# Fast-product units for most of the down projection of two SwiGLU blocks

**Profiler page.** How to read it: one execution, slowest core, us unless ns; L and a number is a source line. 1 busy time by engine, 2 the same in 40 slices (tenths; PEclk the granted TensorE clock), 3 DMA queues, 4 the chain that set the end, 5 groups by cost and what they waited for, 6 DMA issues and landing times.

```text
span 1079.7 us, 20865 instructions
## 1 busy us (share of the span) xinstructions
PE 1055.2 (98%) x8731; PEld 1048.1 (97%) x8731; DVE 693.6 (64%) x1019; ACT 438.0 (41%) x658; POOL 526.0 (49%) x311
## 2 busy tenths in 40 slices
PE   8999999999999999999999999999999999999996
PEld 7999999999999999999999999988999999999996
DVE  6999921288856865732624336889995026886476
ACT  4555532155553343332322324446555113555234
POOL 4355654255658254754553556225566433556321
PEclk9999999999999999999999999999999999999999
DMA  8133244234345040542322344103434323432402
GB/s 257 35 103 106 75 115 117 79 99 118 96 136 141 1 123 18 144 116 67 114 87 79 112 116 110 40 11 88 118 98 118 88 69 99 117 104 84 121 26 80
DMA packets 195002, 103.30 MB, mean 96 GB/s; under 512 B 4420, under 2 KB 193428, under 8 KB 194901
## 3 DMA queue, kind: packets, MB, share of 16 engines
q1 hardware_dynamic: 194827, 101.85, 33.1%
q10 hardware_dynamic: 82, 0.12, 0.1%
HBM read 99.74 MB, written 2.48 MB: 95 GB/s over the span
## 4 chain that ended last, share of the span: by engine, by line
PE 88%; DVE 7%; ACT 2%; issue 1%; DMA 1%; POOL 0%; ACTq 0%; DVEq 0%; POOLq 0%
PE ps L1342 14%; PE ps L1339 14%; PE ps L1340 14%; PE ps L1322 14%; PE ps L1324 14%; PE ps L1323 14%; DVE x L1198 1%; DVE xl L944 1%; DVE x L1179 1%; PE ps L1385 1%; DMA raw<-in_ffn_wd_dram 1%; DVE form_lo L995 1%; PE ps L1386 1%; PE ps L1445 1%; PE ps L1392 1%
## 5 line engine op out<-in xcount | busy, mean ns | idle before, releaser
L572 POOL TENSOR_TENSOR wl<-raw,wh 128x512 fp32r<-128x512 f32 x120 | 222.6, 1883 | 225.5 <-DVE raw L970 184.5
L618 ACT ACTIVATE wh<-raw 128x1024 fp32r<-128x1024 f32 (+3 forms) x203 | 238.4, 1178 | 185.4 <-DMA raw<-in_ffn_wd_dram 100.0
L1322 PE MATMUL ps<-form_hi,wh 128*128 128x260 f32 x640 | 181.6, 284 | 3.9 <-ACT temps L618 3.9
L1324 PE MATMUL ps<-form_hi,wl 128*128 128x260 f32 x640 | 181.1, 283 | 0.0
L1323 PE MATMUL ps<-form_lo,wh 128*128 128x260 f32 x640 | 180.9, 283 | 0.0
L1339 PE MATMUL ps<-xh,wh 128*128 128x260 f32 x640 | 167.0, 282 | 0.7 <-ACT yp L618 0.7
L1340 PE MATMUL ps<-xl,wh 128*128 128x260 f32 x640 | 166.5, 282 | 0.0
L564 POOL TENSOR_TENSOR wl<-raw,wh 128x1536 fp32r<-128x1536 f32 (+2 forms) x36 | 108.4, 3020 | 103.1 <-ACT wh L618 103.1
L1339 PE MATMUL ps<-hid_hi,wh 128*128 128x260 f32 x544 | 141.9, 282 | 0.0
L1340 PE MATMUL ps<-hid_lo,wh 128*128 128x260 f32 x544 | 141.8, 282 | 0.0
L1322 PE MATMUL ps<-xh,wh 128*128 128x260 f32 x480 | 136.8, 285 | 2.8 <-DVE temps L1002 1.5
(11 more groups left out here) (225 smaller groups left out, 2368.0 us busy)
## 6 DMA issues: line engine op xcount, KB each, us to landing
raw<-in_ffn_wg_dram SPq DMA_DIRECT2D x80, 256.0 KB, 3.3
raw<-in_w_in_dram SPq DMA_DIRECT2D x40, 512.0 KB, 3.9
raw<-in_ffn_wd_dram SPq DMA_DIRECT2D x16, 768.0 KB, 5.8
b<-in_ffn_wu_dram SPq DMA_DIRECT2D x40, 256.0 KB, 3.4
raw<-in_ffn_wu_dram SPq DMA_DIRECT2D x40, 256.0 KB, 3.0
raw<-in_ffn_wd_dram SPq DMA_DIRECT2D x16, 640.0 KB, 5.1
raw<-in_w_out_dram SPq DMA_DIRECT2D x7, 512.0 KB, 4.0
xrow<-in_x_prompt_dram SPq DMA_DIRECT2D x4, 512.0 KB, 5.5
```

The costliest lines, as they stand in the source:

```text
L572: nc.gpsimd.tensor_tensor(wl_slot[:, s, :], raw_slot[:, s, :], wh_slot[:, s, :].bitcast(F32), ALU.subtract).then_inc(lo_ready, 1)
L618: return nc.scalar.activation(out, in_, ACT.Copy)
L1322: mm(out, hi, vh, start=start and n == 1, stop=False, skip_group_check=more)
L1324: ins = mm(out, lo, vh, start=False, stop=n == count, skip_group_check=more)
```

**Starting point.**

| what | value |
|---|---|
| time, median of 3 runs | 1081.25 us (1079.03 to 1082.61) |
| profiled execution | 1081.52 us, span 1079.7 us |
| mean granted TensorE clock | 0.994 |
| PE (TensorE matmul) busy | 1055.2 us, 98% of the span, 8731 instructions |
| DVE (VectorE) busy | 693.6 us, 64% |
| ACT (ScalarE) busy | 438.0 us, 41% |
| POOL (GpSimd) busy | 526.0 us, 49% |
| DMA | 103.30 MB, 96 GB/s mean |

**Reference program.**

```python
def swiglu(x, wg, wu, wd):
    hid = jax.nn.silu(jnp.einsum('btd,df->btf', x, wg)) * jnp.einsum('btd,df->btf', x, wu)
    return jnp.einsum('btf,fd->btd', hid, wd)
...
    x = layer_norm(ALPHA * x + 0.5 * swiglu(x, ffn1_wg, ffn1_wu, ffn1_wd), ln1_g, ln1_b)
...
    x = layer_norm(ALPHA * x + 0.5 * swiglu(x, ffn2_wg, ffn2_wu, ffn2_wd), ln3_g, ln3_b)
```

**Change tried.** The 22 hidden tiles now form groups of 8, 8 and 6. For the first two groups the down product is made by seven half products of four blocks, as the gate and up products are, for two output tiles at a time: four such units for a group, which follow the first gate and up unit of the next group. Their moving operands are the hidden tiles and four combinations of them, which VectorE makes as the hidden tiles come. The last group is multiplied plainly, with 6 hidden tiles in place of 10. From the third unit on, T1 and T3 are written to PSUM, in the two banks of pair 3, before they are rounded. ScalarE applies Silu in place of the sigmoid, so VectorE's products of the gate with its sigmoid go. The residual is taken as 2 alpha x with the whole down product, in the same instruction that adds the first product, so the scaling passes and the factor 0.5 go, and the epsilon of the first and last layer norm is four times what it was.

```diff
-    SPANS = ((2, 12), (12, KF))
-    HELD = (12, KF - 12)
-    DOWN_PAIR = ((3, 0, 2, 1, 3, 0, 2, 1), (3, 0, 1, 3))
+    GROUPS = (8, 8, 6)
+    GROUP_AT = [sum(GROUPS[:g]) for g in range(len(GROUPS))]
+    LAST_GROUP = len(GROUPS) - 1
+    assert sum(GROUPS) == KF and LAST_GROUP == 2 and max(GROUPS[:-1]) == 2 * HK and not any(g % 2 for g in GROUPS)
+    UNITS = [None]
+    for g in range(len(GROUPS)):
+        for f in range(max(GROUP_AT[g], 2), GROUP_AT[g] + GROUPS[g]):
+            UNITS.append(("up", f))
+            if g and f == GROUP_AT[g]:
+                UNITS += [("down", g - 1, j) for j in range(K // 2)]
+    NU = len(UNITS) - 1
+    LAST_UP = KF - 1
+    assert NU % 2 == 0 and UNITS[NU] == ("up", LAST_UP)
+    DOWN_PAIR = (3, 0, 1, 3)
...
+        def thirteen_whole(n, p):
+            return ps[:, 6:8, 0:kblocks(p) * P] if p > 2 else thirteen(raw_slot, n, p)
+        def fourth_whole(i):
+            return even32[:, 0, :] if i == 0 else half(xl32[:, i, :], 1)
+        MID_NO = {}
+        for f in range(GROUP_AT[-1]):
+            if f not in GROUP_AT:
+                MID_NO[f] = len(MID_NO) + 1
+        MIDS = [MID_NO[GROUP_AT[g] + GROUPS[g] - 1] for g in range(LAST_GROUP)]
...
-                def gated(f):
...
-            def weight_sums(n, f):
-                b11, b21, b22, t1, t2, t4 = (slot[n, name, f] for name in ("B11", "B21", "B22", "T1", "T2", "T4"))
+            def weight_sums(n, p):
+                b11, b22, t2 = (slot[n, name, p] for name in ("B11", "B22", "T2"))
+                no, cols = unit_no(n, p), kblocks(p) * P
                 for name in ("B11", "B22"):
-                    dve.wait_ge(land[slot[n, name, f]], landed[n, name, f])
-                dve.wait_ge(b12_in[f % 2], 16 * (10 * n + f // 2))
-                if free[n, "T1", f]:
-                    dve.wait_ge(w_used, max(free[n, "T1", f], free[n, "T3", f]))
-                tt(thirteen(raw_slot, n, f), raw_slot[:, b11:b22 + 1:2, :],
-                   b12[:, f % 2, :].unsqueeze(1).broadcast_to([P, 2, HK * P]), ALU.add).then_inc(t13_made, 1)
-                dve.wait_ge(t13_made, pair_no(n, f))
-                if free[n, "T2", f]:
-                    dve.wait_ge(w_used, free[n, "T2", f])
-                tt(raw_slot[:, t2, :], raw_slot[:, t1, :], raw_slot[:, b22, :], ALU.add).then_inc(t2_made, 1)
-                dve.wait_ge(t2_made, pair_no(n, f))
-                dve.wait_ge(land[b21], landed[n, "B21", f])
-                if free[n, "T4", f]:
-                    dve.wait_ge(w_used, free[n, "T4", f])
-                tt(raw_slot[:, t4, :], raw_slot[:, t2, :], raw_slot[:, b21, :], ALU.add).then_inc(t4_made, 1)
...
+                def fourth_sum(f, pair):
+                    ins = tt(fourth_whole((f - GROUP_AT[group_of(f)]) // 2), bank(pair, 0), even32[:, 1, :], ALU.subtract)
+                    ins.then_inc(s.mid_made if f in MID_NO else s.mid_step, 1)
+                    if f not in MID_NO:
+                        step.n += 1
+                def mid_sums(f, pair):
+                    i = (f - GROUP_AT[group_of(f)]) // 2
+                    dve.wait_ge(s.hid_round, f + 1)
+                    if f % 2 == 0:
+                        fourth_sum(f, pair)
+                        return
+                    if i:
+                        dve.wait_ge(s.mid_made, MID_NO[f - 1])
+                    else:
+                        dve.wait_ge(s.mid_step, step.n)
+                    first = step.on(stt(mid32[:, 1, i, :], fourth_whole(i), -1.0, bank(pair, 1), ALU.mult, ALU.subtract))
+                    tt(mid32[:, 0, i, :], even32[:, 1, :], bank(pair, 1), ALU.subtract)
+                    dve.wait_ge(s.mid_step, first)
+                    tt(mid32[:, 2, i, :], mid32[:, 1, i, :], bank(pair, 0), ALU.add).then_inc(s.mid_made, 1)
+                def mid_rest(f):
+                    i = (f - GROUP_AT[group_of(f)]) // 2
+                    dve.wait_ge(s.mid_round, MID_NO[f])
+                    if f % 2:
+                        ins = tt(mid_lo[:, :, i, :], mid32[:, :, i, :], mid_hi[:, :, i, :].bitcast(F32), ALU.subtract)
+                    if f % 2 == 0 or i == 0:
+                        ins = tt(half(xl[:, i, :], 1), fourth_whole(i), half(xh[:, i, :], 1).bitcast(F32), ALU.subtract)
+                    ins.then_inc(s.mid_ready, 1)
...
-                def gated_first(f):
-                    tt(bank(f % 2, 0), gate_sum, bank(f % 2, 0), ALU.mult).then_inc(s.gated1, 1)
-                def hid_pair(f):
-                    tt(bank(f % 2, 1), gate_on2, bank(f % 2, 1), ALU.mult).then_inc(s.gated2, 1)
-                    dve.wait_ge(s.gated1, f - 1)
-                    dve.wait_ge(s.gated2, f - 1)
-                    dve.wait_ge(s.up1, f - 1)
-                    dve.wait_ge(s.up2, f - 1)
-                    tt(pair_of(f % 2), two(up_sum), pair_of(f % 2), ALU.mult).then_inc(s.hid_made, 1)
-                def part(d):
-                    dve.wait_ge(w_used, number[n, "down", 0, d])
-                    y = two(x32[:, d, :])
-                    stt(y, pair_of(DOWN_PAIR[0][d]), 0.5, y, ALU.mult, ALU.add).then_inc(s.part, 1)
...
+                def hid_pair(p):
+                    f = UNITS[p][1]
                     dve.wait_ge(s.on1, f - 1)
                     dve.wait_ge(s.on2, f - 1)
+                    dve.wait_ge(u_taken, unit_no(n, p))
+                    dve.wait_ge(q_taken, unit_no(n, p))
+                    both = pair_of((p + 1) % 2)
+                    tt(both, two(up_sum), both, ALU.mult).then_inc(s.hid_made, 1)
+                def onto(p, y, product):
+                    if UNITS[p][1] == 0:
+                        return stt(y, y, 2.0 * ALPHA, product, ALU.mult, ALU.add)
+                    return tt(y, y, product, ALU.add)
+                def down_first(p):
+                    j, q, no, done = UNITS[p][2], (p + 1) % 2, unit_no(n, p), parts_no(p - 1)
+                    if done:
+                        dve.wait_ge(s.part, done)
+                    else:
+                        residual_free(2 * n)
+                    dve.wait_ge(kept, 3 * no)
+                    a, b = half(x32[:, 2 * j, :], 0), x32[:, 2 * j + 1, :]
+                    onto(p, a, first_p).then_inc(p_taken, 1)
+                    onto(p, b, first_uq).then_inc(u_taken, 1)
+                    dve.wait_ge(p_taken, no)
+                    dve.wait_ge(w_used, number[n, "P2", p])
+                    tt(a, a, bank(q, 0), ALU.add)
+                    dve.wait_ge(u_taken, no)
+                    dve.wait_ge(w_used, number[n, "Q3", p])
+                    b = half(b, 0)
+                    tt(b, b, bank(2, q), ALU.add).then_inc(s.part, 1)
+                def down_second(p):
+                    j = UNITS[p][2]
+                    dve.wait_ge(w_used, number[n, "P7", p])
+                    y = half(x32[:, 2 * j + 1, :], 1)
+                    tt(y, y, bank((p + 1) % 2, 1), ALU.subtract).then_inc(q_taken, 1)
+                def down_fourth(p):
+                    dve.wait_ge(w_used, number[n, "Q4", p])
+                    onto(p, half(x32[:, 2 * UNITS[p][2], :], 1), bank((p + 1) % 2, 1)).then_inc(s.part, 1)
...
-            def scale_residual(n, tiles):
-                    ts(x32[:, k, :], x32[:, k, :], ALPHA, None, ALU.mult).then_inc(norm[n].turn, 1)
...
+                def moving(name, p, k):
+                    if UNITS[p][0] == "up" and name in form_of:
+                        return form(form_hi, form_of[name])[:, k, :], form(form_lo, form_of[name])[:, k, :]
+                    if UNITS[p][0] == "up":
+                        return quarter(xh, *x_of[name])[:, k, :], quarter(xl, *x_of[name])[:, k, :]
+                    if name == "P1":
+                        at = one_at(GROUP_AT[UNITS[p][1]] + 2 * k)
+                        return one_hi[:, at, :], one_lo[:, at, :]
+                    if name in ("P2", "Q4"):
+                        tokens = 0 if name == "P2" else 1
+                        return two_hi[:, tokens, k, :], two_lo[:, tokens, k, :]
+                    if name == "P7":
+                        return half(xh[:, k, :], 1), half(xl[:, k, :], 1)
+                    return mid_hi[:, form_of[name], k, :], mid_lo[:, form_of[name], k, :]
+                def half_product(name, weight, p, out, start=True):
+                    done(run(out, [(block_of((n, weight, p), k), *moving(name, p, k)) for k in range(kblocks(p))],
+                             start=start, more=not start), n, name, p)
...
+                def unit(p):
+                    q, no = (p + 1) % 2, unit_no(n, p)
+                    y_bank, x_bank, z_bank = bank(q, 0), bank(q, 1), bank(2, q)
+                    down = UNITS[p][0] == "down"
+                    pe.wait_ge(lo_ready, lo_no[n, "B11", p])
+                    banks_free(p - 2)
+                    if down:
+                        pe.wait_ge(s.hid_ready, GROUP_AT[UNITS[p][1] + 1] - 1)
+                    half_product("P1", "B11", p, x_bank)
```

(118 more changed lines are left out.)

635 lines of the change are left out of this document (342 added, 293 removed).

**Effect.** The kernel now needs 2.0% more time.

The changed kernel takes 1102.61 us (median of 4 runs, 1101.62 to 1104.17), the kernel before 1080.19 us beside it. The ratio is 1.0198, with a 95% interval of 1.0185 to 1.0211: 22 us slower, where 19 us faster was forecast.

What follows compares the result with a forecast made beforehand. TensorE was taken to bound the kernel where the change acts: 1081.25 us less 23 us of matmuls, plus 4 us of allowances (2 for first combinations, 2 for shorter plain tiles), gives 1062 us, range 1056 to 1073 us.

Steps and rivals of the forecast that it cites:

- TensorE bounds both stages, and 192 matmuls of 0.120 us go, 23 us: Gate and up pairs and plain down products: TensorE is busy without a gap, so 192 fewer matmuls save 23 us.
- A gate and up tile takes VectorE 9.3 us: First group's VectorE cycle: 10.12 us less scaling 1.44 and gate products 0.67, plus combinations 1.3, gives 9.3, under 10.1.
- A down unit has the same weight sums but fewer other steps: Down units made by half products: VectorE's work was said to have fewer other steps than gate and up; no size given.
- 2 us where the combinations are first needed: Where a down unit first needs combinations: 2 us allowed for the longer VectorE and ScalarE chain missing its slot.
- 2 us for the shorter plain tiles ahead of the norms: Last plain down tiles ahead of the norms: being shorter, they were allowed a cost of 2 us.
- The clock was taken as it stood before: Whole kernel: the sum has no clock term; matmuls stay at the earlier kernel's 0.120 us each.
- The way to the other side: 28 units making combinations: VectorE and ScalarE's chain sets an 11.1 us cycle, not 10.1, costing 28 us, ending near 1086 us.
- The chance of 0.05: Whole kernel: chance given to the change being slower by over 0.3%.
- a margin called thin: VectorE's 9.3 us a tile against TensorE's 10.1 us; the longer VectorE and ScalarE chain could miss its slot.

**Why the prediction was wrong.**

The main cause of the measured outcome: TensorE got 192 matmuls less, as forecast, but VectorE got more work in the units, and the plain matmuls that covered VectorE and GpSimd ahead of the norms became fewer. TensorE now waits where VectorE or GpSimd sets the pace, and runs at a lower clock behind several of the waits. The two traces, cut at the same places of the program, give 43.1 us lost against 23.0 us of matmuls saved: 24.0 us in the units of seven half products, 17.7 us around the norms behind the two SwiGLU blocks. Of the same 43.1 us, 24.7 us are idle time of TensorE, and 18.4 us are matmuls that took longer than before.

With the two slow residual additions of the down units cut to 4 columns the kernel took 1089.8 us against 1102.6 us. With groups of 8, 6 and 8 hidden tiles, nothing left out, it took 1093.7 us, although TensorE had 24 matmuls more, and the loss around the norms fell to 1.5 us.

- **TensorE bounds both stages, and 192 matmuls of 0.120 us go, 23 us: right as a count and as a price.** The instruction count fell from 8731 to 8539. The step from there to the path failed: the stretches of the units became 25.1 and 21.9 us longer, where 96 more matmuls are worth 11.5 us.
- **A gate and up tile takes VectorE 9.3 us: near as work, wrong as a cycle.** The work measured 8.95 us on the mean of two neighbouring tiles, the cycle from start to start 10.23 us in both. The estimate held no waits. The waits are new: T4 moved behind the low parts of T1 and T3, so in every second tile VectorE stands idle 1.16 us while ScalarE rounds them, and in every tile about 0.7 us while ScalarE rounds the hidden tile ahead of the combinations. The cost to TensorE is small here, about 0.1 us a unit.
- **A down unit has the same weight sums but fewer other steps: the step that failed.** No sum was made for it. Its cycle on VectorE measured 10.86 us against TensorE's 10.1 us. The two additions of kept products from SBUF onto the residual took 3.06 us for 780 columns, where an addition of 260 columns with one operand in PSUM took 0.41 us. They had been counted as fewer steps and not priced; the nearest row of the kernel before was its 520-column scaling in SBUF at 1.52 us, not the additions of 0.41 us. Additions of 260 and 520 columns from SBUF took 0.43 and 0.70 us in the last norm while GpSimd was idle, so about 1.9 of the 3.06 us are GpSimd's part (an estimate from these rows). Cutting the two additions gave 12.8 us, at nearly the same clock. With 0.6 us of other work moved into the wait of 1.16 us, the cycle fell to 10.53 us and the time to 1096.8 us, so the wait counts too.
- **2 us where the combinations are first needed: too small by the four group ends.** The wait measured 5.8 us in four pieces. It wasn't the local order: with the combinations' low parts made first the time was 1101.7 us, and TensorE's wait moved to the next read of a bank (7.6 to 11.8 us). VectorE's load before it is what is late.
- **2 us for the shorter plain tiles ahead of the norms: the largest term that was mis-sized.** It measured 17.7 us, not 2: 8.5 us more idle time, and the rest matmuls that took longer, with a granted clock of 0.92 and 0.85 in the two plain stretches (before 1.00 and 0.97). The plain tiles were counted as cost only, not as cover. VectorE's norm sums and GpSimd's low parts ran under 10 hidden tiles a product, 60 matmuls or 7.2 us; now they have 36 matmuls, 4.3 us. GpSimd works without a gap ahead of the first norm's end, its instructions take 1.72 to 1.76 us beside VectorE's sums in place of 1.29 us, and TensorE waits 2.8 us for it. Behind that norm TensorE waits 2.2 us for the rounded input of the next block (0.6 us before). In the last norm TensorE waits 4.1 us for the first half of the output, whose normalisation used to run under the plain tiles of the other half; that wait was 0.6 us before, but the one for the second half fell from 3.8 to 2.0 us. The sums alone account for part (1096.1 us with most of them left out); two hidden tiles more in the plain group bring the loss to 1.5 us.
- **The clock was taken as it stood before: a term that was put at nothing.** The mean granted clock fell from 0.994 to 0.979, about 33 us more at the lower level (1.2 GHz), or 16 to 17 us of time (an estimate). Behind the wait of 4.1 us in the last norm, TensorE's steps from the first 8 transposes of the output to the 12 matmuls at the end of that group took 8.5 us, and 4.8 us before. Over that last stretch the clock was 0.85 (before 0.97); with groups of 8, 6 and 8 it was 0.96. So a wait can cost more than its own length. By how much is not fixed: the kernel before has a wait of 3.8 us near its end, in 15 us with a granted clock of 0.89, and in the 19 us behind the new wait of 4.1 us it was 0.55. No run isolated the clock, and where it falls differs between traces: from 40 to 60 us it was 0.83 in the changed kernel and 0.91 with the two additions of the down units cut, although these come later.
- **The way to the other side was named right in kind**: a cycle of VectorE and ScalarE of 11.1 us in 28 units with combinations. It measured 10.23 us there; the cycle over TensorE's stood in the 16 down units, which the sentence left out. The chance of 0.05 was far too low for a margin called thin.

The sums in PSUM aren't the cause: with T1 and T3 back in SBUF the kernel took 1104.4 us.

Left open: how the rest of the loss in the units (24.0 us less the 12.8 us) divides. The traces show 5.8 us of waits for the combinations, and a granted clock of 0.83 over 30 us near the openings of the two blocks, where it was 1.00 before, worth about 5 us (an estimate); no run took either away alone. The cause of the 3.4 us in the mixing block is open too; no run tried to isolate it.

**What to carry to other kernels.**

When matmuls are taken out of an engine that is never idle, ask for each stretch what ran under them, and compare it with the cover that is left: a stretch saves nothing beyond the point where the next engine's cycle shows. Build that cycle from start to start with its waits for other engines in it, and price each new instruction by a row with its operands in the same places (both in SBUF, or one in PSUM) and the same neighbour at work. Where a large plain group stands ahead of a reduction, keep it: two hidden tiles given back to it made the kernel 8.9 us faster with 24 matmuls more. When waits of TensorE are added, compare its granted clock behind them too: here the matmuls that took longer made up 18.4 of the 43.1 us lost.

**What the runs showed of the hardware.**

An addition on VectorE with both operands in SBUF depends on what GpSimd does at that time. In the last norm of the changed kernel the same instruction, at the same shape, took 1.07 us while GpSimd still made low parts and 0.43 us behind them:

```profile
1058.33 1.07 DVE L1316 TENSOR_TENSOR temps<-temps,x 128x260 f32<-128x260 f32 x1
...
1060.65 0.43 DVE L1316 TENSOR_TENSOR temps<-temps,x 128x260 f32<-128x260 f32 x1
```

The slow additions of the down units stood at 147.46 to 150.52 us, beside three low parts of GpSimd that ran from 147.24 to 151.68 us.

With the norm sums cut to 4 columns, length hardly counts any more, and the same instruction took 0.16 us with GpSimd idle and 1.28 us when it started 0.03 us behind one of GpSimd:

```profile
1051.62 0.16 DVE L1317 TENSOR_TENSOR temps<-temps,x 128x4 f32<-128x4 f32 x1
...
1053.10 1.28 DVE L1317 TENSOR_TENSOR temps<-temps,x 128x4 f32<-128x4 f32 x1
...
1053.07 1.29 POOL L629 TENSOR_TENSOR wl<-raw,wh 128x512 fp32r<-128x512 f32 x1 [4.33 <-ACT wh L687]
```

GpSimd's instruction ended at 1054.36 us and VectorE's at 1054.38 us. So VectorE's addition was held until GpSimd's instruction was over.

By the Trainium skill, "SBUF — State Buffer", section "SBUF: two separate sides", VectorE and GpSimd share one pair of ports, an operation of VectorE with two SBUF inputs takes it against a GpSimd operation that reads SBUF, and whoever starts first blocks the other for the whole instruction. The traces agree where GpSimd is first: 1.28 against 0.16 us for 4 columns, 1.07 against 0.43 us for 260, while operations with one operand in PSUM stay at 0.41 to 0.43 us beside the same GpSimd work. In the other direction they agree in kind: GpSimd's 512-column low parts took 1.72 to 1.76 us beside VectorE's long sums and 1.29 us beside the short ones. That VectorE holds GpSimd for a whole instruction was not isolated by a run.
